# Fill projections of the second block's mixers: from eight plain 512-column groups to sixteen rounded 256-column groups

## The chip, the cores and the metric

One core of a Trainium2 chip runs one program. The metric is the device time of one execution in microseconds (us), the median of several runs. The core's engines are PE (matrix products), DVE (VectorE), ACT (ScalarE), POOL (GpSimd) and SP, whose queue issues every load here.

## The reference, cut to what matters

The program computes two blocks in sequence on 256 tokens of width 1024 in fp32: a first block of two layers with mixture-of-experts, then a second block of two layers. A layer of the second block is feed-forward, mixer, feed-forward. The mixer is where the change lies:

```
h = rms_norm_2(x, mix_norm[l])
(sb_q, sb_k, sb_v, mla_cq, mla_ckv, mla_kr, nsa_q, ck, cv, sk, sv, wk, wv,
 nsa_gate, merge_gate) = split(h @ w_in[l])
o_sb  = stick_breaking_attention(sb_q, sb_k, sb_v)
o_mla = mla_attention(mla_cq, mla_ckv, mla_kr, ...)
o_nsa = nsa_attention(nsa_q, ck, cv, sk, sv, wk, wv, nsa_gate, ...)
y = sigmoid(merge_gate) over the three branches, times o_branch @ proj_branch
x = x + y @ w_out[l]
```

Of `h @ w_in`, the columns `nsa_q` (512), `sk, sv, wk, wv` (512) and `merge_gate` (3072) are called the fill projections: 4096 columns, 16 MB of weights in each layer.

## The kernel before, in words

**Precision.** PE takes fp32 operands or operands rounded to fp32r. Most large products are made in three rounded products: an operand is split into a high part (ACT copies it to fp32r) and a low part (DVE subtracts the high part from the operand and writes fp32r); `mm3` (L852) then adds high x high, high x low and low x high. The fill projections are the exception: plain fp32 operands, one `T.matmul` each, which the profile shows as two matmul instructions.

**Slots.** Weights pass through a ring of 1 MB slots (`SLOT` = 2048 fp32 per partition). `load` (L688) takes the next slot in turn and waits until the piece that was there is free. In the second block six of the thirteen slots are lent to other tiles, and `lend(own[:-1])` (L833) leaves seven for the ring. A piece that is cut into high and low parts frees its slot when its low part is made; a fill piece, when it has been multiplied.

**The mixer's front.** `to_hT` turns the normalised rows and `scaled_hT` makes the high and low parts of h (in the arena); `whole_hT` (L2314) writes a third, plain fp32 copy to `hT`, for the fill projections. Then nine pieces are cut and multiplied: features 0 to 4, then pieces 5 and 6 (`sb_v`) and 7 and 8 (latent columns and gates). Between pieces 5 to 8 `compress` runs the products of the compression weights: four loads, two behind piece 5 and two behind piece 6. SP's order is: pieces 0 to 5, two compression loads, piece 6, two compression loads, pieces 7 and 8, `uq`, fill, `ukv`, fill and so on (L766 to L785).

**The fill stretch.** After the front, PE's program is written out by hand: `weave` (L107) takes steps of the attention streams in turn and puts a step of the generator `fillers` (L1560) behind each. There are three stages: A is stick-breaking attention with the preparation of the latent attention (`mla_prepare`); B is latent attention with the preparation and compressed branch of the sparse attention (`nsa_prepare`, `compressed`); C is its selected and windowed branches. Eight fill groups of 512 columns times two token tiles give sixteen passes through PSUM bank 7, each of four steps. ACT copies each pass out (`E.filled`), and PE begins the next pass behind it. ACT's program is woven in the same pattern; DVE's has no fill steps. Every engine runs its program in order.

**What depends on the fill.** The sparse attention's preparation waits for the first four passes; the merge gates for the last.

Of the kernel before, what the change touches and what calls it, by code (L numbers as in the profile page):

```python
# [15 lines left out]
P = 128  # L16
# [25 lines left out]
LENT = 6  # L42
LAST_SLOT = 13024
# [50 lines left out]
def run(steps):  # L94
    for _ in steps:
        pass
# [172 lines left out]
def build(nc, A, consts, n_col, n_row):  # L269
# [37 lines left out]

    busy_r = nc.alloc_sbuf_tensor_at("busy_r", [P, 512], F32R, offset=gates_at)
# [143 lines left out]
    mx.hT_high, mx.hT_low = a.take(KT, S, rounded=True), a.take(KT, S, rounded=True)  # L452
# [73 lines left out]
    E.hT_whole = Event(nc, "hT_whole", [(u, k) for u in (6, 9) for k in (0, 4, 5, 6, 1, 2, 3, 7)])  # L526
# [67 lines left out]
    E.fill = Event(nc, "fill", keys(2, 8, TT, 2))  # L594
    E.filled = Event(nc, "filled", keys(2, 8, TT))
# [51 lines left out]

    def turned_in(u, k):

        return (0, 1, 2, 3, 5, 6, 7, 0)[k] if u >= 5 else k % 4  # L650
# [28 lines left out]
    fill_cols = [C_NQ, C_SK] + [C_MERGE + br * D + n * 512 for br in range(3) for n in range(2)]  # L679
# [4 lines left out]
    def sync_program():  # L684
# [148 lines left out]
        lend(own[:-1])  # L833
# [10 lines left out]
    def tensor_program():  # L844
# [67 lines left out]
        def to_hT(u, between=None, after=lambda k: None):  # L912
# [6 lines left out]
            if u >= 5:  # L919
# [8 lines left out]
                T.wait_ge(*(E.hT_whole if u in norm_of_mix else E.hT_dve).at(u, 0))  # L928
# [589 lines left out]
        def mixer(l):  # L1518
# [3 lines left out]
            for n in range(10):  # L1522
# [5 lines left out]
                if n >= 4:  # L1528
                    T.wait_ge(*(E.mi_act.at(l, ("f", n - 4)) if n % 2 else E.mi_dve.at(l, ("f", n - 4))))
                elif n:  # L1530

                    T.wait_ge(*E.hT_whole.at(u, 3 + n))
# [20 lines left out]
            T.wait_ge(*E.hT_whole.at(u, KT - 1))  # L1553
# [6 lines left out]
            def fillers():  # L1560
                for n in range(8):
                    slots = [got["fill", l, n, s] for s in range(2)]
                    for t in range(TT):
                        if n + t:
                            T.wait_ge(*(E.filled.at(l, n, 0) if t else E.filled.at(l, n - 1, 1)))
                        for s, (slot, *landed) in enumerate(slots):
                            if t == 0:
                                T.wait_ge(*landed)
                            for k in range(4):
                                i = mm(psum[:, 7, :], hT[:, s * 4 + k, t * P:(t + 1) * P], slot[:, k * 512:(k + 1) * 512],  # L1570
                                       s + k == 0, s * 4 + k == KT - 1)
                                if k == 3:
                                    i.then_inc(*E.fill.inc(l, n, t, s))
                                if k % 2 and s + k < 4:
                                    yield
                        filled[0] += 1
                        yield
# [20 lines left out]
            for br in range(3):  # L1598
# [6 lines left out]
                if br == 1:  # L1605
                    T.wait_ge(*E.filled.at(l, 7, 1))
# [52 lines left out]
    def scalar_program():  # L1659
# [392 lines left out]
        def nsa_prepare(l, fill):  # L2052
            C.wait_ge(*E.filled.at(l, 1, 1))
# [17 lines left out]
        def compressed(l, fill):  # L2071
            for t in range(TT):
# [6 lines left out]
                yield  # L2079

        def mixer(l):
# [28 lines left out]
            def fillers():  # L2110
                for n in range(8):
                    for t in range(TT):
                        yield
                        yield
                        yield
                        C.wait_ge(*E.fill.at(l, n, t, 1))
                        dst = (mx.nq, mx.kv)[n][:, t, :] if n < 2 else mx.merge[:, (n - 2) // 2, t, n % 2 * 512:(n % 2 + 1) * 512]
                        af(dst, psum[:, 7, :], ACT.Copy).then_inc(*act.ev(E.filled, l, n, t))
                        filled[0] += 1
                        yield  # L2120
# [4 lines left out]

            fill = fillers()
# [57 lines left out]
    def vector_program():  # L2184
# [120 lines left out]
        def scaled_hT(u, high, low, scale):  # L2305
            for k in range(KT):
# [4 lines left out]
                if k == 0 and u in norm_of_mix:  # L2311
                    whole_hT(u, scale, (0,))
# [367 lines left out]
        def stick_breaking(l):  # L2680
            for n in range(4):
                yield
                V.wait_ge(*E.sb_z.at(l, n))
                tt(mx.sp, mx.sp, wide(K("strict"), 2), ALU.mult).then_inc(*dve.ev(E.sb_sp, l, n))
                yield
# [3 lines left out]
                tt(mx.z, psum[:, 2:4, 0:3 * P], wide(K("strict_add"), 2), ALU.add).then_inc(*dve.ev(E.sb_add, l, n))  # L2689
                yield  # L2690
# [124 lines left out]
        def nsa_prepare(l):  # L2815
            V.wait_ge(*E.filled.at(l, 1, 1))
# [55 lines left out]
        def compressed(l):  # L2872
# [3 lines left out]
            for t in range(TT):  # L2876
# [7 lines left out]
                tt(mx.E, mx.E, deep(stat[:, 0:8], 32), ALU.subtract).then_inc(*dve.ev(E.cs_dve, l, t, "sub"))  # L2884
                yield
# [11 lines left out]
                cp(mx.pT[0:32, :, :], psum[0:32, 4:6, :].rearrange("p b (h c) -> p (b h) c", h=4)).then_inc(*dve.ev(E.cs_dve, l, t, "pT"))  # L2897
                yield
# [4 lines left out]
        def mixer(l):  # L2903
# [4 lines left out]
            whole_hT(u, scale, (4, 5, 6))  # L2908
            pieces = cuts("mi", l, 9, False)
            for n in range(10):  # L2910
                if n % 2 == 0:
                    next(pieces)
                    if n == 0:
                        whole_hT(u, scale, (1, 2, 3, 7))
# [14 lines left out]

# [121 lines left out]
```

## Time and profile before

| | us |
|---|---|
| Median of 3 runs (2718.17 to 2720.91) | 2720.52 |
| Profiled execution: span on the core (the profile shows no other time of it) | 2716.4 |
| Front of the first mixer, from its first rounded product to the fill | 1470 to 1526 |
| Fill stretch, first mixer (A to about 1606, B to 1691, C to 1738) | 1526 to 1738 |
| Fill stretch, second mixer | 2243 to 2456 |

The runs lie 1.8 to 4.5 us above the profiled span, which is the time inside the execution that the profile covers. In the rows below, times in a timeline are us from the span's start; the brackets hold the engine's idle time just before and what released it.

### The profile page before, as it was taken

To read this page: it belongs to the slowest core of one execution; us is meant where nothing else is said; L and a number is where in the kernel's file an instruction comes from. 1 tells how busy PE (TensorE), PEld (TensorE's weight loads), DVE (VectorE), ACT (ScalarE), POOL (GpSimd) and SP (SyncE) were. 2 spreads that over 40 slices of the span, in tenths; PEclk is the share of its full clock that TensorE was granted. 3 is DMA by queue.
4 is the path that set the end of the run, shared out by engine and by line. 5 is a ranking of instruction groups with operands and counts; after the bars stand their busy time and mean duration, and the time that the engine had idled before them with its cause. 6 is when DMAs were issued, how large, how long until landed. Compare 5 with 4: busy or idle time off the path is not lost.

```text
span 2716.4 us, 28729 instructions
## 1 busy us (share of the span) xinstructions
PE 2304.8 (85%) x12062; PEld 1395.0 (51%) x12062; DVE 1089.4 (40%) x1748; ACT 808.6 (30%) x1180; POOL 1.2 (0%) x5
## 2 busy tenths in 40 slices
PE   7977766667787667766999998999999999899999
PEld 4532111113552111112888644678888885447887
DVE  3331000103741000103765534667667554446774
ACT  4321000002520000002444432544454444235542
POOL 0000000000000000000000000000000000000000
PEclk9999888988988988888999999999999999999999
DMA  9799999999459999999756522456566573225662
GB/s 379 300 369 421 422 421 421 422 421 352 169 220 422 421 422 421 421 421 359 198 186 171 171 93 78 139 147 191 190 171 187 191 202 104 78 78 161 173 192 79
DMA packets 329761, 705.23 MB, mean 260 GB/s; under 512 B 15873, under 2 KB 227073, under 8 KB 277280
## 3 DMA queue, kind: packets, MB, share of 16 engines
q1 hardware_dynamic: 329632, 703.40, 70.7%
q8 instruction: 95, 1.56, 0.2%
q14 instruction: 34, 0.28, 0.0%
HBM read 702.30 MB, written 1.05 MB: 259 GB/s over the span
## 4 chain that ended last, share of the span: by engine, by line
PE 62%; DMA 27%; DVE 7%; ACT 3%; issue 1%; SPq 1%; DVEq 0%; ACTq 0%
PE psum L846 59%; DMA ring<-in_moe_w_up 12%; DMA ring<-in_moe_w_down 8%; DMA ring<-in_moe_w_gate 7%; PE psum L850 2%; DVE arena L2186 2%; DMA arena<-in_ada_w 1%; ACT ring L1661 1%; ACT xn L1661 1%; DVE lent_r L2186 1%; SPq L695 0%; DVE arena L2197 0%; DVE arena L2503 0%; DVE ring L2503 0%; ACT arena L1661 0%
## 5 line engine op out<-in xcount | busy, mean ns | idle before, releaser
L846 PE MATMUL psum<-ring,arena 128*32 128x512 f32 (+1 forms) x3192 | 614.4, 681 | 246.3 <-DMA ring<-in_moe_w_up 81.4
L846 PE MATMUL psum<-lent_r 128*128 128x512 f32 (+1 forms) x3344 | 612.7, 346 | 3.0 <-DVE lent_r L2186 2.8
L846 PEld LDWEIGHTS psum<-lent_r 128*128 128x128 f32 x3344 | 526.1, 190 | 89.7 <-issue 6.9
L846 PEld LDWEIGHTS psum<-ring,arena 128*32 128x32 f32 (+1 forms) x3192 | 153.2, 129 | 696.2 <-issue 235.5
L2186 DVE TENSOR_TENSOR lent_r<-ring,lent_r 128x2048 fp32r<-128x2048 f32 (+1 forms) x161 | 351.8, 2186 | 204.7 <-ACT lent_r L1661 204.7
L1661 ACT ACTIVATE lent_r<-ring 128x2048 fp32r<-128x2048 f32 (+1 forms) x161 | 294.1, 1832 | 288.2 <-PE psum L846 213.2
L1661 ACT ACTIVATE arena<-psum 128x512 f32<-128x512 f32 (+2 forms) x103 | 55.4, 575 | 852.4 <-PE psum L846 795.6
L846 PE MATMUL psum<-ring,hT 128*128 128x512 f32 x512 | 245.5, 613 | 6.5 <-ACT ring L1661 5.1
L846 PE MATMUL psum<-lent_r,arena_r 128*128 128x512 f32 x1056 | 242.4, 392 | 0.0
L846 PE MATMUL psum<-arena 128*32 128x512 f32 (+6 forms) x664 | 196.8, 490 | 35.7 <-DVE ring L2503 11.2
L2186 DVE TENSOR_TENSOR arena<-psum,arena 128x512 f32<-128x512 f32 (+2 forms) x21 | 20.3, 978 | 515.3 <-PE psum L846 515.3
L846 PEld LDWEIGHTS psum<-lent_r,arena_r 128*128 128x128 f32 x1056 | 198.5, 188 | 43.1
L846 PEld LDWEIGHTS psum<-ring,hT 128*128 128x128 f32 x512 | 91.5, 193 | 102.3 <-issue 85.7
L2200 DVE TENSOR_REDUCE arena<-psum 128x512 f32<-128x1024 f32 x88 | 107.8, 1225 | 82.4 <-PE psum L846 82.3
L846 PE MATMUL psum<-arena_r,lent_r 128*128 128x512 f32 (+1 forms) x576 | 125.8, 379 | 3.2 <-DVE lent_r L2186 1.9
L2186 DVE TENSOR_TENSOR arena<-psum,gate_b 128x512 f32<-128x512 f32 x16 | 10.3, 686 | 269.7 <-PE psum L846 269.7
L846 PEld LDWEIGHTS psum<-arena 128*32 128x32 f32 (+4 forms) x664 | 70.6, 166 | 90.7 <-issue 27.1
L846 PEld LDWEIGHTS psum<-arena_r,lent_r 128*128 128x128 f32 x576 | 102.5, 190 | 25.4 <-DVE lent_r L2186 2.3
L2197 DVE COPY arena<-psum 128x256 f32<-128x256 f32 (+5 forms) x96 | 49.9, 528 | 153.4 <-PE psum L850 85.2
L2186 DVE TENSOR_TENSOR arena_r<-ring,arena_r 128x2048 fp32r<-128x2048 f32 (+1 forms) x38 | 82.8, 2179 | 70.6 <-ACT arena_r L1661 70.6
L1661 ACT ACTIVATE arena_r<-arena 128x256 fp32r<-128x256 f32 x88 | 36.7, 418 | 210.4 <-DVE arena L2186 210.4
L1661 ACT ACTIVATE ring<-psum 128x512 f32<-128x512 f32 (+3 forms) x84 | 47.0, 579 | 163.7 <-PE psum L846 121.5
(180 smaller groups left out, 1619.2 us busy)
## 6 DMA issues: line engine op xcount, KB each, us to landing
ring<-in_moe_w_gate SPq DMA_DIRECT2D x119, 1024.0 KB, 26.3
ring<-in_moe_w_up SPq DMA_DIRECT2D x119, 1024.0 KB, 26.1
ring<-in_moe_w_down SPq DMA_DIRECT2D x112, 1024.0 KB, 26.3
ring<-in_ffn_wi SPq DMA_DIRECT2D x176, 512.0 KB, 5.1
ring<-in_w_in SPq DMA_DIRECT2D x46, 1024.0 KB, 5.2
ring<-in_ffn_wo SPq DMA_DIRECT2D x44, 1024.0 KB, 4.9
ring<-in_ada_w SPq DMA_DIRECT2D x40, 1024.0 KB, 8.2
arena<-in_moe_w_gate SPq DMA_DIRECT2D x9, 1024.0 KB, 25.7
```

The costliest lines, as they stand in the source:

```text
L846: return T.matmul(out, lhsT, rhs, start=start, stop=stop, **kw)
L850: return T.transpose(out, in_, ident[0:k, 0:k])
L1661: return C.activation(out, a, f, **kw)
L2186: return V.tensor_tensor(out, a, b, op)
L2197: return V.tensor_copy(out, a)
L2200: return V.tensor_reduce(out, a, AX.X, op)
```

## The change

It gives the fill projections rounded operands in three products. The groups become sixteen of 256 columns; each covers both token tiles, in the two halves of bank 7, and again has four steps, now of twelve matmuls each. ACT makes the high part of group n + 1 into one of two buffers after the first of its four steps of group n; DVE makes the low part in place, in the group's own slot, in steps that are woven between its others, and PE waits for it. Group 0's parts are made ahead of `mla_prepare`. The high and low parts of h must now live through the fill stretch: the high part lies where the plain copy was, the low part and the two buffers for high parts take three slots from the ring, which has four left for the whole second block. `whole_hT` and its waits go.

```diff
+SPLIT = 3
+FILLS, FILL_W = 16, 256
...
-    mx.hT_high, mx.hT_low = a.take(KT, S, rounded=True), a.take(KT, S, rounded=True)
+    split_at = N_SLOT - LENT - SPLIT
+    mx.hT_high, mx.hT_low = hT_r, own_r[:, split_at, :].rearrange("p (k s) -> p k s", k=KT)
+    mx.fill_high = [own_r[:, split_at + 1 + n, :] for n in range(2)]
...
         def fill_loads(layer, i):
-            for h in range(2):
-                load(("fill", layer, i, h), E.fill.at(layer, i, 1, h), half_chunk(A["w_in_2"][layer], h, fill_cols[i], 512))
+            for n in (2 * i, 2 * i + 1):
+                load(("fill", layer, n), E.fill.at(layer, n), cols_chunk(A["w_in_2"][layer], fill_cols[n], FILL_W))
...
-        lend(own[:-1])
+        lend(own[:split_at])
...
-                T.wait_ge(*(E.hT_whole if u in norm_of_mix else E.hT_dve).at(u, 0))
+                T.wait_ge(*E.hT_dve.at(u, 0))
...
             def fillers():
+                for n in range(FILLS):
+                    w = (mx.fill_high[n % 2], rounded_slot(got["fill", l, n][0]))
+                    if n:
+                        T.wait_ge(*E.filled.at(l, n - 1))
+                    T.wait_ge(*E.fill_low.at(l, n))
                     for t in range(TT):
+                        tok = slice(t * P, (t + 1) * P)
+                        for k in range(KT):
+                            i = mm3(psum[:, 7, t * FILL_W:(t + 1) * FILL_W], (high[:, k, tok], low[:, k, tok]),
+                                    tuple(v[:, k * FILL_W:(k + 1) * FILL_W] for v in w), k == 0, k == KT - 1)
+                            if k == 3 or (k == 7 and t == 0):
+                                yield
+                    i.then_inc(*E.fill.inc(l, n))
+                    filled[0] += 1
+                    yield
...
+        def fill_high(l, n):
+            slot, *landed = got["fill", l, n]
+            C.wait_ge(*landed)
+            if n >= 2:
+                C.wait_ge(*E.fill.at(l, n - 2))
+            af(mx.fill_high[n % 2], slot, ACT.Copy).then_inc(*act.ev(E.fill_high, l, n))
...
             def fillers():
+                for n in range(FILLS):
+                    yield
+                    if n + 1 < FILLS:
+                        fill_high(l, n + 1)
+                    yield
+                    yield
+                    C.wait_ge(*E.fill.at(l, n))
...
+            fill_high(l, 0)
             fill = fillers()
             mla = mla_prepare(l, fill)
...
-        def whole_hT(u, scale, ks):
-            for k in ks:
-                ts(hT[:, k, :], psum[:, turned_in(u, k), 0:S], scale[:, k:k + 1]).then_inc(*dve.ev(E.hT_whole, u, k))
...
+        def fill_low(l, n):
+            slot = got["fill", l, n][0]
+            V.wait_ge(*E.fill_high.at(l, n))
+            tt(rounded_slot(slot), slot, mx.fill_high[n % 2].bitcast(F32), ALU.subtract).then_inc(*dve.ev(E.fill_low, l, n))
...
+            def fillers():
+                for n in range(1, FILLS):
+                    yield
+                    fill_low(l, n)
+                    yield
+                    yield
+                    yield
...
+            fill_low(l, 0)
+            fill = fillers()
             mla = mla_prepare(l)
             next(mla)
-            weave(iter(()), 0, (stick_breaking(l), STEPS_A[1]), (mla, STEPS_A[2]))
+            weave(fill, STEPS_A[0], (stick_breaking(l, fill), STEPS_A[1]), (mla, STEPS_A[2]))
```

DVE's weaves of stages B and C take the same generator, as ACT's and PE's do, and its `stick_breaking`, `nsa_prepare` and `compressed` call it at the places where ACT's do.

## Rows read from the trace of the kernel before

**Rows 1.** The page: span, and busy time of the tensor engine.
```profile
span 2716.4 us, 28729 instructions
PE 2304.8 (85%) x12062; PEld 1395.0 (51%) x12062; DVE 1089.4 (40%) x1748; ACT 808.6 (30%) x1180; POOL 1.2 (0%) x5
```

**Rows 2.** Windows, first mixer: busy us per engine, clock, DMA share, GB/s.
```profile
1470.00:1526.00 56.00, 55.05 (x476) 51.27 (x478) 31.56 (x41) 23.31 (x32) 0.00 (x0) 1.00 0.71 211
1526.00:1606.00 80.00, 76.89 (x300) 40.13 (x300) 29.32 (x66) 32.00 (x49) 0.00 (x0) 1.00 0.30 98
1606.00:1691.00 85.00, 72.17 (x317) 37.58 (x313) 40.43 (x132) 22.39 (x55) 0.00 (x0) 0.98 0.25 82
1691.00:1738.00 47.00, 41.75 (x258) 23.80 (x257) 26.96 (x107) 27.12 (x83) 0.00 (x0) 1.00 0.21 68
```

**Rows 3.** Windows of the fill stretch, both mixers.
```profile
1526.00:1738.00 212.00, 190.81 (x872) 101.51 (x870) 96.72 (x305) 81.50 (x187) 0.00 (x0) 0.99 0.26 85
2243.00:2456.00 213.00, 192.80 (x872) 102.56 (x873) 97.25 (x305) 81.76 (x190) 0.00 (x0) 0.98 0.26 85
```

**Rows 4.** Groups by form, 1526 to 1738: fill products (busy us, mean ns).
```profile
L846 PE MATMUL psum<-ring,hT 128*128 128x512 f32 x256 | 122.2, 610 | 3.2 <-ACT ring L1661 2.6 <-ACT arena L1661 0.7
```

**Rows 5.** Timeline of PE: start, duration, operation, count.
```profile
1476.29 28.77 PE L846 MATMUL psum<-arena_r 128*128 128x256 f32 x216
1506.87 5.73 PE L846 MATMUL psum<-arena_r 128*128 128x512 f32 x24
...
1573.69 3.60 PE L846 MATMUL psum<-ring,hT 128*128 128x512 f32 x8
```

**Rows 6.** Groups by form, 1440 to 1800: rounding one 128x2048 slot.
```profile
L2186 DVE TENSOR_TENSOR arena_r<-ring,arena_r 128x2048 fp32r<-128x2048 f32 x17 | 39.0, 2292 | 35.2 <-ACT arena_r L1661 35.2
L1661 ACT ACTIVATE arena_r<-ring 128x2048 fp32r<-128x2048 f32 x17 | 32.5, 1914 | 22.4 <-PE psum L846 22.4
```

**Rows 7.** Timeline of all engines around the compression products.
```profile
1504.98 1.96 PE L846 MATMUL psum<-ring,early_f 128*32 128x128 f32 x64
1505.15 1.91 ACT L1661 ACTIVATE arena_r<-ring 128x2048 fp32r<-128x2048 f32 x1 [1.91 <-PE psum L846]
...
1507.10 2.29 DVE L2186 TENSOR_TENSOR arena_r<-ring,arena_r 128x2048 fp32r<-128x2048 f32 x1 [1.53 <-ACT arena_r L1661]
...
1509.31 2.14 DVE L2186 TENSOR_TENSOR early_f<-ring,col_sb 64x240 f32<-64x240 f32 x4
...
1512.67 1.95 PE L846 MATMUL psum<-ring,early_f 128*32 128x128 f32 x64
```

**Rows 8.** DMA issues, 1440 to 1560: KB each, median us to landing.
```profile
ring<-in_w_in SPq DMA_DIRECT2D x13, 1024.0 KB, 6.2
...
ring<-in_w_in SPq DMA_DIRECT2D x2, 832.0 KB, 4.5
```

**Rows 9.** Timeline of all engines at the end of the rounded projections.
```profile
1524.70 0.83 ACT L1661 ACTIVATE ring<-psum 128x416 f32<-128x416 f32 x2 [3.39 <-PE psum L846]
...
1525.65 0.69 DVE L2186 TENSOR_TENSOR xn<-ring 128x512 f32<-128x512 f32 x1
```

**Rows 10.** Timeline of PE: first products of the latent attention.
```profile
1529.99 0.88 PE L850 MATMUL psum<-const_sb,ring 128*128 128x128 f32 x6 [1.36 <-DVE ring L2186]
```

**Rows 11.** Timeline of ScalarE: squares for the sparse attention.
```profile
1616.53 1.56 ACT L1661 ACTIVATE xn<-arena 128x1024 f32<-128x1024 f32 x2
```

**Rows 12.** Timeline of PE: after that preparation.
```profile
1638.62 2.57 PE L850 MATMUL psum<-const_sb,arena 128*128 128x128 f32 x16 [1.65 <-DVE arena L2197]
...
1655.62 0.66 PE L850 MATMUL psum<-const_sb,ring 128*128 128x128 f32 x4 [0.93 <-DVE ring L2186]
```

**Rows 13.** Timeline of PE: idle time and what follows.
```profile
1623.82 1.84 PE L846 MATMUL psum<-arena 96*128 96x128 f32 x8 [3.44 <-DVE ring L2503]
1625.45 4.63 PE L846 MATMUL psum<-ring,hT 128*128 128x512 f32 x8
```

**Rows 14.** Window just after that idle time.
```profile
1624.00:1627.00 3.00, 3.00 (x10) 2.12 (x11) 2.73 (x11) 2.44 (x8) 0.00 (x0) 0.52 0.28 107
```

More of the change, by code:

```diff
@@ L646, in parts, with rounded_slot @@
         return cut_bufs[st, c][(p + (st == "ff" and c % 2 == 0)) % 2]
+    def rounded_slot(slot):
+        return own_r[:, next(n for n in range(split_at) if slot_of[n] is slot), :]
     def turned_in(u, k):
@@ L2110, in fillers @@
             def fillers():
[L2111 to L2120, printed above, removed]
+                for n in range(FILLS):
[5 more added lines that the diff above has]
+                    C.wait_ge(*E.fill.at(l, n))
+                    out, c0 = ((mx.nq, 0), (mx.kv, 0), (mx.merge[:, 0], 0), (mx.merge[:, 0], 512), (mx.merge[:, 1], 0),
+                               (mx.merge[:, 1], 512), (mx.merge[:, 2], 0), (mx.merge[:, 2], 512))[n // 2]
+                    c0 += n % 2 * FILL_W
+                    af(out[:, :, c0:c0 + FILL_W], psum[:, 7, :].rearrange("p (t c) -> p t c", t=TT), ACT.Copy).then_inc(
+                        *act.ev(E.filled, l, n))
+                    filled[0] += 1
+                    yield
             def nsa_all():
@@ L2684, in stick_breaking @@
                 tt(mx.sp, mx.sp, wide(K("strict"), 2), ALU.mult).then_inc(*dve.ev(E.sb_sp, l, n))
+                next(fill, None)
                 yield
@@ L2689, in stick_breaking @@
                 tt(mx.z, psum[:, 2:4, 0:3 * P], wide(K("strict_add"), 2), ALU.add).then_inc(*dve.ev(E.sb_add, l, n))
+                next(fill, None)
                 yield
@@ L2813, in squeezed_key, with nsa_prepare @@
             cp(dup, wide(rr, 2)).then_inc(*dve.ev(E.cm_dve, l, "dup"))
-        def nsa_prepare(l):
-            V.wait_ge(*E.filled.at(l, 1, 1))
+        def nsa_prepare(l, fill):
+            next(fill, None)
+            V.wait_ge(*E.filled.at(l, 3))
             cos, sin = (K(n).rearrange("p (t d) -> p t d", t=TT) for n in ("cos64", "sin64"))
@@ L2870, in nsa_prepare, with compressed @@
             yield
-        def compressed(l):
+        def compressed(l, fill):
             E4 = mx.E.rearrange("p (b a) n -> p b a n", b=2)
@@ L2884, in compressed @@
                 tt(mx.E, mx.E, deep(stat[:, 0:8], 32), ALU.subtract).then_inc(*dve.ev(E.cs_dve, l, t, "sub"))
+                next(fill, None)
                 yield
@@ L2897, in compressed @@
                 cp(mx.pT[0:32, :, :], psum[0:32, 4:6, :].rearrange("p b (h c) -> p (b h) c", h=4)).then_inc(*dve.ev(E.cs_dve, l, t, "pT"))
+                next(fill, None)
                 yield
@@ L2946, in after @@
                     cut("mo", l, 0, n - 5)
-            weave(iter(()), 0, (attention(nsa_units, 12 + 12 * l, bufs=mx.bufs, after=after), 1))
+            weave(spaced(fill, SPACED), STEPS_C, (attention(nsa_units, 12 + 12 * l, bufs=mx.bufs, after=after), 1))
+            run(fill)
             o_low(0)
```

47 lines of the change are left out of this document (13 added, 34 removed).

## The prediction

> **What bounds the kernel now.** I read the page, then windows over the second block, then for one mixer the timelines of PE, DVE and ACT side by side. PE is the busy engine: 2304.8 of 2716.4 us [rows 1]. The change touches only the two mixers, so what counts is their front (1470 to 1526) and their fill stretch. In the front PE is busy 55.1 of 56 us; in the fill stretch it is busy 76.9 of 80 in stage A, 72.2 of 85 in B, 41.8 of 47 in C [rows 2]. Look at the other columns too: DVE and ACT are less than half busy in most stages, and the DMA share is 0.2 to 0.3. Both mixers look alike (212 and 213 us) [rows 3], so each term below is worked out on the first and counted twice. Within the stretch the fill products take 122.2 us of PE [rows 4]. They fill time in which the attention chains are on DVE and ACT; where PE still waits, as at the end of the sparse attention's preparation [rows 12], the chain is the bound and shorter fill work gives nothing.
>
> **The products.** Eight fill instructions of the old kind take 3.60 us, 0.45 each [rows 5]; a step is four of them, 1.80 us. A rounded product with 256 columns takes (28.77 - 5.73) / 192 = 0.120 us: of the 216 in that row 24 are 512 wide, which take 5.73 in the next row [rows 5]. A new step is twelve, 1.44 us. So 64 steps a mixer save 0.36 each, 23.0 us, if PE is the bound in every one. The weight loads are the same 128x128, in a stretch that keeps this pace, so I see no reason for a price above 0.120.
>
> **What is added.** Per mixer 16 high parts on ACT at 1.91 and 16 low parts on DVE at 2.29 [rows 6]: 31 and 37 us, in a stretch where ACT is busy 82 and DVE 97 of 212 [rows 3]. They would fit by sum. But both engines run in order, and each part stands in front of a link of a chain.
>
> **Front: four slots, +6.0 us.** With four slots each load waits for the load four places before it. Piece 7 is four behind the second compression load, which PE frees at 1504.98 + 1.96 = 1506.9 [rows 7]; before, it was seven behind and long there. Loads of this kind land 4.5 us (832 KB) to 6.2 us (1 MB) after issue [rows 8]; behind another just issued I take 5.4, so 1512.3. Then ACT makes the high part (1.91), DVE the low part (2.29), and DVE's next work in order is the compression's second sum (2.14), which PE waits for: 1512.3 + 6.4 = 1518.7 instead of 1512.67 [rows 7]. ACT's copy for the first compression is queued behind the same wait. With the two landings the term is 5.1 to 6.8. The other loads have time: SP reaches them with at least two pieces of PE work ahead, in the feed-forward parts too.
>
> **Start of stage A, +4.1 us.** ACT makes group 0's high part after the gates, at 1525.5 [rows 9], so to 1527.4; DVE waits for it and makes the low part to 1529.7, and only then begins the latent norms, which began at 1525.65 [rows 9]. PE's first latent product moves from 1529.99 [rows 10] to 1534.1. Group 0's first step ends in idle time. Bounds: 2.3 (the low part alone) and 4.2 (both).
>
> **Rest of stage A, -4.5 us.** 27 steps save 9.7. Against that I go through DVE's and ACT's programs in order, with the durations above: the low part of group 1 ahead of the first softplus mask costs PE 1.2 us, the high part of group 2 ahead of the first exponential 2.2, group 3's low part ahead of the second mask 0.8, group 4's high part ahead of the second exponential 0.5, and 0.5 for the rest: 5.2. Later pairs fall beside longer fill runs. Bounds: -9.7 (all hidden) and +6.3 (seven low parts, 16.0, all on the path).
>
> **Stage B, +6.3 us.** From ACT's squares at 1616.53 [rows 11] DVE works nearly without a gap until PE gets the turned queries and keys at 1638.62, and PE waits 1.65 us for it [rows 12]. The low parts of groups 8 and 9 are woven into exactly this run: +4.6. Group 10's low part stands ahead of the probabilities that PE waits 0.93 us for at 1655.62 [rows 12]: +2.3. Group 11's pair stands between the second compressed score and its probabilities, 4.2 us of which PE's steps cover 1.1: +3.1. Group 12's: +1.3. Sum 11.3; of the 24 steps some 14 still count (the other ten end in those waits): -5.0. Bounds: -8.6 (24 steps, all hidden) and +11.5 (five low parts, no step counting).
>
> **Stage C, -2.8 us.** Twelve steps, -4.3; two pairs, of which about 1.5 shows, since PE's waits in C are short and DVE has gaps beside them. Bounds -4.3 and +0.3.
>
> **The plain copy, -0.4 us.** The last turn no longer waits for one of eight small DVE instructions; the others ran beside PE.
>
> **Clock, +3.0 us.** After PE sat idle 3.44 us, eight old fill instructions took 4.63 instead of 3.60 [rows 5, 13], and the granted clock of that stretch was 0.52, the lower of the two levels [rows 14]. The changed kernel makes new gaps of this size or longer: in front of the second compression product, before the turned queries and keys, and one or two of 3 to 4 us in B. I charge two falls of 1.5 a mixer, the rest falling into waits. Bounds 0 and 7. The Trainium skill, "TensorE: Matmul & The Clock Gate", section "HAM oscillation", goes further: it says that gaps between groups of products bring the array back to half rate, so that a kernel with many waits loses more than the waits. By that rule this term would be that of rival 3 below; the trace agrees for the one gap shown.
>
> **Sum.** 6.0 + 4.1 - 4.5 + 6.3 - 2.8 - 0.4 + 3.0 = 11.7 us a mixer, 23.4 in all: from the profiled 2716.4 to 2739.8. The median of the runs is 4.1 above that span, so 2744. All lower bounds together give -31 (2689), all upper ones +71 (2792).
>
> **Rivals.**
> 1. Faster: the fill stays the bound. If DVE and ACT fit every part into their gaps, A, B and C save 22.6 (63 steps), less 6.0, 4.1 and plus 0.4: -12.9 a mixer, 2695. For it: PE's 76.9 of 80 in A, DVE's 40 of 85 in B [rows 2]. Against it: in B the parts stand inside a run without gaps. It decides at B's probabilities and turned keys: if PE waits for them no longer than before, this is right. Chance 0.17.
> 2. Four slots cost nothing. If piece 7 is there in time (loads land sooner on a quiet queue), 6.0 and one fall of the clock go: 4.2 a mixer, 2729. For it: the DMA share. Against it: the shortest landing row, 4.5 us [rows 8], and 6.4 of cutting make 10.9, where 5.8 lie between the two compression products [rows 7]. Chance 0.18.
> 3. More falls of the clock: four a mixer that all count, at 2.2 us, midway between the 1.5 taken and 3 (half of the 6.3 us that the work of rows 13 spans): 17.5 a mixer, 2756. For it: that gap and its clock [rows 13, 14]. Against it: most new gaps end in waits for DVE, where a slower PE before them costs nothing. Chance 0.14.
> 4. Even: A hides its parts (5.2) and B its last two pairs (4.4): 2.1 a mixer, 2725. For it: DVE's 29 of 80 in A [rows 2]. Against it: the parts stand ahead of links, not behind them. Chance 0.09.
> 5. It does not do what it says, if a rounded product costs more than 0.120 with the tokens as weights. The bound from above would be the old 0.45 for a quarter of the columns, which no row comes near; I give it no chance of its own.
>
> **How the numbers follow.** The forecast has 0.42; its own range is 2732 to 2756. What a measurement of this kernel can tell from no change is about 0.2%, 5.4 us. Faster: rival 1 and a rest, 0.18. Same: most of rival 4, 0.07. Slower: forecast, rivals 2 and 3, the rest of 4, 0.75. The range 2706 to 2766 takes in rivals 2, 3 and 4 and leaves out most of rival 1 and the upper bounds.
>
> **What would show it.** In the profile after: fill products of 128x256 near 0.120 us each (step saving right); PE idle 4 us or more, in two pieces, before the second compression product, with ACT's cut before it released by a DMA (front right; no such wait is rival 2); the first latent product 9.4 us behind the start of ACT's copies of the last projection instead of 5.3 [rows 9, 10]; stage B some 6 us longer and stage A, from that product, some 4.5 shorter. A fill stretch shorter than 200 us would make the prediction wrong.

## The result and the profile after

The change makes the kernel slower: 2764.51 us median (2754.76 to 2764.93, four runs) against 2719.35 for the kernel before beside it, ratio 1.0165 [1.0149, 1.0181]. The forecast was 2744 with a range of 2706 to 2766, slower. The sign and the range held, the range by 1.5 us; the forecast's own narrower range, 2732 to 2756, did not. The loss is 45 us where 24 were forecast.

The page after, the lines that answer to [rows 1]: PE works 11 us less in a span 47 us longer, so it stands still 58 us more.

```profile
span 2763.6 us, 30865 instructions
PE 2293.8 (83%) x13086; PEld 1517.5 (55%) x13086; DVE 1153.6 (42%) x1764; ACT 866.3 (31%) x1212; POOL 1.2 (0%) x5
```

The windows of the first mixer (front, A, B, C), against [rows 2]; then the fill stretch, against [rows 3]. Columns are the stretch and its length, then busy us of PE, PEld, DVE, ACT and POOL, the granted clock as a share of 2.4 GHz, DMA share and GB/s.

```profile
1470.00:1539.00 69.00, 58.29 (x487) 53.51 (x487) 28.84 (x33) 24.68 (x32) 0.00 (x0) 0.91 0.65 175
1539.00:1626.00 87.00, 77.32 (x535) 65.47 (x532) 48.06 (x75) 46.61 (x61) 0.00 (x0) 0.94 0.32 97
1626.00:1718.00 92.00, 69.68 (x496) 63.27 (x495) 53.15 (x137) 33.33 (x61) 0.00 (x0) 0.83 0.23 69
1718.00:1763.00 45.00, 38.71 (x355) 33.02 (x354) 30.88 (x109) 30.51 (x85) 0.00 (x0) 1.00 0.22 71
```

```profile
1539.00:1763.00 224.00, 185.71 (x1381) 161.76 (x1379) 132.09 (x321) 110.44 (x207) 0.00 (x0) 0.91 0.26 81
```

See the clock column: 0.98 to 1.00 before, now 0.91, 0.94 and 0.83 in three stages. Read the lengths from events, not from window edges. The table below takes the start of six marked PE instructions in every kernel's timeline: the turn of the normalised rows (zero), the second compression product, the first latent product, the first latent scores, the first scores of the sparse attention, and the unused products behind stage C. It gives the us between them in the first mixer, their sum, and the sum in the second mixer. The experiments are in it too. The table is finer than a difference of medians: the first mixer itself begins between 1461.4 and 1473.3 us in these executions, and at 1466.9 and 1462.0 in two whose programs are the same up to there (before; before, squares).

```
                      front  start      A      B      C     sum   2nd mixer
before                45.79  17.32  80.10  81.25  46.61  271.07   271.08
after                 55.14  22.93  78.36  92.90  44.85  294.18   294.66
four slots only       56.22  19.94  80.10  81.79  46.62  284.67   284.75
load order            46.51  28.95  78.01  91.74  44.85  290.06   287.69
 + group 0 early      46.29  23.10  76.75  92.84  44.84  283.82   284.37
fillers in B          55.01  23.04  78.44  88.45  44.84  289.78   294.83
no low parts          55.11  20.96  76.46  79.21  43.86  275.60   276.08
low parts on GpSimd   55.43  22.72  80.96  93.48  43.90  296.49   296.99
six slots             44.51  21.43  76.76  92.86  44.83  280.39   280.60
two products          55.32  23.71  72.05  89.33  41.78  282.19   281.11
combined              44.51  17.31  76.73  89.98  44.78  273.31   273.07
 + fillers            44.94  17.31  76.74  93.22  44.79  277.00   275.52
before, squares       45.65  17.31  80.10  78.95  46.61  268.62   269.70
combined, moved       44.49  17.31  76.75  82.24  44.82  265.61   265.62
```

Each mixer is 23.1 and 23.6 us longer, 46.7 of the 47.2 by which the span grew. It lies in the front (+9.4), the start (+5.6) and stage B (+11.7); A and C are 1.7 and 1.8 shorter.

**Front.** Timeline of all engines around the second compression product, against [rows 7]:

```profile
1505.80 1.95 PE L856 MATMUL psum<-ring,early_f 128*32 128x128 f32 x64
1508.30 5.68 SPq L705 DMA_DIRECT2D ring<-in_w_in  x4
1518.00 1.91 ACT L1665 ACTIVATE arena_r<-ring 128x2048 fp32r<-128x2048 f32 x1 [14.06 <-DMA ring<-in_w_in]
1519.94 2.29 DVE L2202 TENSOR_TENSOR arena_r<-ring,arena_r 128x2048 fp32r<-128x2048 f32 x1 [13.68 <-ACT arena_r L1665]
1520.12 0.63 PE L856 MATMUL psum<-const_sb,early_f 128*128 128x32 f32 x2 [6.58 <-ACT early_f L1665]
1524.26 3.47 PE L856 MATMUL psum<-ring,early_f 128*32 128x128 f32 x64 [3.50 <-DVE early_f L2202]
```

The links are those of the prediction: ACT waits for piece 7 by DMA, and behind it stand the copy that PE waits 6.58 us for and then the sum that it waits 3.50 us for. Only the landing is later, 9.7 us after the issue at 1508.30. The DMA view of 1490 to 1530 shows why (one figure for each us):

```profile
GB/s 170 300 218 208 142 112 381 408 158 8 39 183 286 221 197 122 0 0 119 272 222 221 203 230 333 342 337 389 179 20 0 0 0 0 0 0 0 86 347 361
```

The nineteenth figure is 1508. For five us the queue moves 203 to 272 GB/s: that is the second half of the compression weights, freed by the same product and issued just ahead of piece 7. Then piece 7 and 8 come at 333 to 389.

**Start.** The first latent product, and the two roundings ahead of it, against [rows 9, 10]:

```profile
1537.79 0.84 ACT L1665 ACTIVATE ring<-psum 128x416 f32<-128x416 f32 x2 [3.39 <-PE psum L856]
1538.53 1.90 ACT L1665 ACTIVATE own_r<-ring 128x2048 fp32r<-128x2048 f32 x1
1540.46 2.29 DVE L2202 TENSOR_TENSOR own_r<-ring,own_r 128x2048 fp32r<-128x2048 f32 x1 [1.83 <-ACT own_r L1665]
1542.86 0.69 DVE L2202 TENSOR_TENSOR xn<-ring 128x512 f32<-128x512 f32 x1
1547.19 1.54 PE L860 MATMUL psum<-const_sb,ring 128*128 128x128 f32 x6 [1.45 <-DVE ring L2202]
```

From ACT's copies to that product 9.4 us, as forecast (5.3 before). The product takes 1.54 instead of 0.88: the clock is at its lower level.

**Stage B.** The chain of waits after, four stretches of it: start, us, what. The four roundings stand in the chain itself.

```profile
1639.15 2.20 DVE own_r L2202
1641.35 0.61 DVE arena L2202
...
1651.58 0.43 DVE arena L2202
1652.04 2.29 DVE own_r L2202
...
1675.26 2.20 DVE own_r L2202
...
1690.69 1.90 ACT own_r L1665
1692.62 2.29 DVE own_r L2202
1694.91 0.42 DVE arena L2202 x2
```

They sum to 10.9 us. And the clock falls: windows of B.

```profile
1640.00:1645.00 5.00, 4.52 (x26) 4.31 (x24) 4.69 (x15) 2.07 (x7) 0.00 (x0) 0.66 0.01 3
1647.00:1650.00 3.00, 2.84 (x14) 2.85 (x15) 2.86 (x9) 1.69 (x2) 0.00 (x0) 0.50 0.74 257
1655.00:1665.00 10.00, 6.78 (x32) 6.09 (x33) 5.84 (x26) 1.91 (x5) 0.00 (x0) 0.66 0.00 0
1675.00:1685.00 10.00, 6.11 (x27) 5.12 (x25) 4.11 (x5) 1.79 (x3) 0.00 (x0) 0.53 0.00 0
1700.00:1705.00 5.00, 5.00 (x31) 4.45 (x31) 2.65 (x11) 0.39 (x1) 0.00 (x0) 0.51 0.00 0
```

With 1520:1525 and 1545:1550 (0.50 each) these are seven stretches in the first mixer, two in the front and start and five in B; the second mixer has six in B. Before there was one, in B [rows 14]. (Either kernel also has one at the turn of the normalised rows in the first mixer; it is not counted.) PE at the turned queries, against [rows 12], waits 3.94 us, then takes 3.68 for what took 2.57:

```profile
1658.22 3.68 PE L860 MATMUL psum<-const_sb,arena 128*128 128x128 f32 x16 [3.94 <-DVE arena L2213]
```

**Products.** Away from waits the pace is the forecast one: from the first start to the last lie three products, 0.36 us, 0.120 each [rows 5].

```profile
1632.20 0.28 PE L856 MATMUL psum<-own_r 128*128 128x256 f32 x1
1632.32 0.40 PE L856 MATMUL psum<-own_r,hT_r 128*128 128x256 f32 x2
1632.56 0.28 PE L856 MATMUL psum<-own_r 128*128 128x256 f32 x1
```

### The profile page after: what moved, and what is told of

Its sections match the earlier page's. It is cut to its first block, busy times and chain, and to the rows that moved or that the text cites. A ratio compares the mean times of both kernels' runs of the same rounds, so it can differ in the third digit from the quotient of the medians.

```text
span 2763.6 us, 30865 instructions
## 1 busy us (share of the span) xinstructions
PE 2293.8 (83%) x13086; PEld 1517.5 (55%) x13086; DVE 1153.6 (42%) x1764; ACT 866.3 (31%) x1212; POOL 1.2 (0%) x5
## 4 chain that ended last, share of the span: by engine, by line
PE 58%; DMA 27%; DVE 9%; ACT 4%; issue 1%; SPq 1%; DVEq 0%; ACTq 0%
PE psum L856 56%; DMA ring<-in_moe_w_up 11%; DMA ring<-in_moe_w_down 8%; DMA ring<-in_moe_w_gate 7%; PE psum L860 3%; DVE arena L2202 2%; DVE own_r L2202 1%; ACT ring L1665 1%; ACT own_r L1665 1%; DMA arena<-in_ada_w 1%; ACT xn L1665 1%; SPq L705 1%; DVE lent_r L2202 1%; DMA ring<-in_w_in 1%; DVE ring L2202 0%
## 5 line engine op out<-in xcount | busy, mean ns | idle before, releaser
L856 PE MATMUL psum<-own_r,hT_r 128*128 128x256 f32 x1024 | 215.7, 310 | 12.1 <-DVE own_r L2202 6.3
L856 PEld LDWEIGHTS psum<-own_r,hT_r 128*128 128x128 f32 x1024 | 173.7, 208 | 24.1 <-issue 7.9
L856 PE MATMUL psum<-own_r 128*128 128x256 f32 x512 | 152.5, 298 | 0.0
L856 PE MATMUL psum<-arena_r,lent_r 128*128 128x512 f32 x480 | 113.9, 398 | 3.1 <-DVE lent_r L2202 1.9
L856 PEld LDWEIGHTS psum<-own_r 128*128 128x128 f32 x512 | 106.5, 208 | 0.0
L856 PEld LDWEIGHTS psum<-arena_r,lent_r 128*128 128x128 f32 x480 | 90.9, 190 | 25.4 <-DVE lent_r L2202 2.3
L860 PE MATMUL psum<-const_sb,arena 128*128 128x128 f32 (+4 forms) x324 | 55.0, 310 | 59.2 <-DVE arena L2202 49.3
```

The source lines that it names most:

```text
L856: return T.matmul(out, lhsT, rhs, start=start, stop=stop, **kw)
L860: return T.transpose(out, in_, ident[0:k, 0:k])
```

## The experiments

The kernel before was measured beside each group of runs, with medians of 2715 to 2718 us; ratios are to it. On that scale the changed kernel's 1.0165 is about 2760. The edits are shortened, and the comments in them are added here.

**Four slots only** (on the kernel before)

```diff
-        lend(own[:-1])
+        lend(own[:4])
```

> The kernel before with one thing of the change alone: from the second block on four slots are taken in turn instead of seven; the fill projections stay as they were. Theory (the front's cost is the order of loads that four slots force: in the changed kernel the scalar engine's cut of the seventh piece waited 14.06 us for a load issued after both halves of the second compression load, and the second compression product came 10.8 us later): the second compression product about 10 us later than in [rows 7], the fill stretch's own loads may be late too (16 halves through four slots, up to 5 us a mixer), feed-forwards as before, together 20 to 30 us above the kernel before, about 2743. Rival (the front was lost to something else of the change, the token parts in other places): within 3 us of the kernel before, about 2720.

2744.71, ratio 1.0109 [1.0092, 1.0126]: 29 us, the upper end of the theory. Front +10.4, start +2.6 (at the lower clock the second compression product takes 3.64 for 1.95 and the products behind it 6.02 for 5.08), stages A and C unchanged: 13.6 us a mixer. The feed-forwards keep their times. More than half of the whole loss is the slots.

**Load order** (on the changed kernel)

```diff
-                piece("mi", layer, 5 + h, half_chunk(w, h, C_SBV, 512))
-                compress_loads(layer, h)
...
+            piece("mi", layer, 6, half_chunk(w, 1, C_SBV, 512))
+            piece("mi", layer, 7, *low_and_gates(w, 0))
+            compress_loads(layer, 1)
+            piece("mi", layer, 8, *low_and_gates(w, 1))
```

> The changed kernel with the seventh piece of the mixer's weights loaded ahead of the second pair of compression loads instead of behind it; nothing else. Theory (load order): the seventh piece then takes the slot that the fifth gives back at about 1499 and lands before 1507, the two idle times of TensorE in the front (6.58 and 3.50 us) go except some 1 to 2 us in which the second compression weights land, and so does the low clock at 1520 to 1525: front 8 to 10 us shorter and 1.5 of clock a mixer, in all 19 to 23 us below the changed kernel, about 2743. Rival (the loads only change places: the compression weights, issued at 1507, land as late as the seventh piece did, 8 to 10 us after issue): 0 to 8 us below, about 2760.

2751.18, ratio 1.0129 [1.0109, 1.0148]: 9 us below the changed kernel, near the rival. The second compression product starts 8.6 us earlier, and gives most of it back: its weights now come late, in two halves.

```profile
1513.55 1.08 PE L857 MATMUL psum<-ring,early_f 128*32 128x128 f32 x32 [1.94 <-DMA ring<-in_cmp_wv]
1519.12 1.94 PE L857 MATMUL psum<-ring,early_f 128*32 128x128 f32 x32 [4.50 <-DMA ring<-in_cmp_wv]
```

From 1508 to 1516 the queue moves 197 to 224 GB/s. So order alone does not do it: two megabytes at that rate, some 10 us, do not fit between two compression products.

**Group 0 early** (on the load order)

```diff
+                    fill_high(l, 0)          # ACT, ahead of the last projection's copy
...
-            fill_high(l, 0)
             fill = fillers()
```

(and the same move of `fill_low(l, 0)` on DVE)

> The last experiment's order of loads, and the first fill group's rounded and low parts made before the last token product's copies instead of behind the gates (one call moved on the scalar engine, one on the vector engine). Theory (the first latent product came 4.1 us later because the two roundings of group 0 stand in the chain from the compressed keys to it): another 4 us a mixer and the low clock at 1540 to 1550 (1.5) less, 8 to 11 us below the last experiment, about 2733. Rival (that chain hides them behind another wait, or the first group's load lands too late to round it so early): within 2 us of the last experiment, or above it.

2746.88, ratio 1.0106 [1.0088, 1.0125]; the medians differ by 4.3, less than the theory, with runs from 2736.94 to 2749.04. The events are clearer: the start is 5.9 us shorter in the first mixer and 4.7 in the second, and stage A begins at full clock. The two roundings were in the chain.

**Fillers in B** (on the changed kernel)

```diff
+                stay_busy({1: 14, 3: 9, 6: 13}.get(n, 0), 5)
                 yield
             T.wait_ge(*E.ns_dve.at(l, "roped"))
...
+                stay_busy(9, 6)
                 T.wait_ge(*E.cs_dve.at(l, t, "p"))
...
+                stay_busy(9, 6)
                 yield
```

> The changed kernel with products of zero use added on TensorE in front of its five longest waits of stage B (36 fp32r products of 512 columns in the first three, 9 before and 9 after each of the two turns of the compressed scores), in banks that nobody reads then; nothing else. Theory 1 (stage B is 11.9 us longer than before because four roundings stand in VectorE's chain, 2.20 + 2.29 + 2.20 and 1.90 + 2.29 of two engines, in sum 10.9; the lower clock costs only what the products on the chain took longer, 1.4 for the turned queries and about 1 behind them): 2 to 3 us a mixer less, about 5 in all, 2760. Theory 2 (the four falls of the clock make it longer, 2.2 each, as the prediction's third rival had it): 7 to 9 us a mixer less, about 2748. Theory 3 (the clock costs nothing there): no change, or some us more for products in the way.

2759.46, ratio 1.0161 [1.0146, 1.0176]: no difference in the median. The windows of B in the two mixers tell two stories:

```profile
1626.00:1718.00 92.00, 78.62 (x600) 68.25 (x598) 56.49 (x158) 36.31 (x73) 0.00 (x0) 1.00 0.26 80
2361.00:2457.00 96.00, 83.99 (x589) 73.96 (x589) 54.65 (x149) 34.25 (x64) 0.00 (x0) 0.91 0.23 68
```

In the first the clock never fell, and B was 4.45 us shorter. In the second it fell to 0.50 in spite of the fillers (2415 to 2425), and B was 1.8 longer. So the falls in B cost about 4.4 us in that mixer, more than theory 1 and less than theory 2, but these fillers don't buy it back reliably. Where the 4.45 lies can be read too: in the first mixer the turned queries come 32.66 us after the first latent scores with the clock up all the way, and 32.67 with two falls ahead of them. Those two cost nothing, since PE waits for DVE there; the other three make up the 4.45, about 1.5 each.

**No low parts** (on the changed kernel; leaves the low part of the fill weights out)

```diff
-                    w = (mx.fill_high[n % 2], rounded_slot(...))
+                    w = (mx.fill_high[n % 2], mx.fill_high[n % 2])
...
-            tt(rounded_slot(slot), slot, ...)
+            w = 64
+            tt(rounded_slot(slot)[:, 0:w], slot[:, 0:w], ...)
```

> The changed kernel with VectorE's low parts of the fill weights left out: it subtracts 64 columns instead of 2048, and the product with the low part multiplies the rounded part a second time, so that TensorE's work is the same. By the runs so far stage B grew by 11.7 us a mixer, of which 4.4 went where an added filler held the clock up. Theory (the rest is VectorE's roundings in its chain, 2.20 + 2.29 + 2.20 + 2.29, less what they hide behind): stage B 6 to 9 us a mixer shorter, the start of stage A 2 us, stage A and C as they were: 16 to 22 us below the changed kernel, about 2744. Rival (TensorE's products would have ended there at the same time anyway): 0 to 5 us below, about 2760.

2725.20, ratio 1.0038 [1.0025, 1.0052]: 35 us below the changed kernel, beyond the theory's 22. B is 13.7 us shorter, 2.0 less than before the change, with the same products. That is more than the 9.0 us of the four low parts, since the waits that they made and falls of the clock behind them go too (its clock in B is 0.91, not 0.83). In A the low parts cost little: 76.45 and 76.68 us without them, 78.00 and 77.91 in two mixers that make them and, like these, begin A with some 3 us at the lower clock. C is 1.0 shorter.

**Low parts on GpSimd** (on the changed kernel)

```diff
-                    fill_low(l, n)               # DVE's woven calls go
...
+        for l in range(2):
+            for n in range(1, FILLS):
+                slot = got["fill", l, n][0]
+                G.wait_ge(*E.fill_high.at(l, n))
+                G.tensor_tensor(rounded_slot(slot), slot, mx.fill_high[n % 2]..., op=ALU.subtract)
```

> The changed kernel with the low parts of groups 1 to 15 made by GpSimd, which has nothing else to do there, instead of VectorE (group 0 stays on VectorE); nothing is left out. Theory (the price is VectorE's time in its chain): if GpSimd takes under the 10 us that a group has in stages A and B, stage B 5 to 9 us a mixer shorter and nothing else: 10 to 18 us below the changed kernel, about 2750. Rival (GpSimd is slower than a group, or its reads slow VectorE's own operations): TensorE waits for low parts, and it comes out at the changed kernel's time or above it, to 2790.

2770.60, ratio 1.0198 [1.0179, 1.0218]: 10 us above the changed kernel, the rival. By the table 2.3 us of it lie in each mixer; 4.2 lie ahead of the first one, where the edit changes nothing, so what is shown is that nothing was gained. Its timeline, GpSimd and DVE together:

```profile
1644.39 4.53 POOL L3037 TENSOR_TENSOR own_r<-ring,own_r 128x2048 fp32r<-128x2048 f32 x1 [10.23 <-ACT own_r L1666]
...
1645.83 3.10 DVE L2211 SCALAR_TENSOR_TENSOR ring<-ring,arena 128x4 f32<-128x4 f32 x1
...
1657.10 0.77 DVE L2203 TENSOR_TENSOR arena<-arena,const_sb 128x256 f32<-128x256 f32 x2
1657.90 0.43 DVE L2203 TENSOR_TENSOR arena<-arena 128x256 f32<-128x256 f32 x1
1658.36 4.85 POOL L3037 TENSOR_TENSOR own_r<-ring,own_r 128x2048 fp32r<-128x2048 f32 x1 [9.45 <-ACT own_r L1666]
1658.37 5.12 DVE L2203 TENSOR_TENSOR arena<-arena,const_sb 128x256 f32<-128x256 f32 x2
```

A DVE pair that takes 0.77 us takes 5.12 when GpSimd has just begun, and one of four columns takes 3.10, until GpSimd's end. GpSimd is fast enough (4.6 us a group), but DVE stands still meanwhile: the 2.29 us became up to 4.35 on the same chain. The Trainium skill, "SBUF — State Buffer", section "SBUF: two separate sides", says that a VectorE operation with two inputs in SBUF and a GpSimd operation that reads SBUF share a pair of ports, and that whichever starts first holds it for its whole instruction. The trace agrees, with these durations.

**Six slots** (on the changed kernel)

```diff
-        lend(own[:split_at])
+        lend([n for n in own[:-1] if n != split_at])
...
+            order[:] = [n for n in order if n < split_at]     # behind the last token piece
...
+            order[2:2] = [split_at + 1, split_at + 2]         # behind the mixer's last load
```

> The changed kernel with six slots instead of four from the second block on, and four only from the last token piece of a mixer to its end: the two slots that hold the rounded fill weights are lent to the loads outside the fill. Theory (the front lost what it had loaded ahead: with four slots three megabytes fewer are there when it starts, and its compression loads move only 200 to 220 GB/s): the second compression product starts 8 to 9 us earlier, the front's low clock goes: 16 to 22 us below the changed kernel, about 2744. Rival (the number of slots is not what makes the seventh piece late, the order of loads alone is): 0 to 6 us below, about 2760.

2738.00, ratio 1.0081 [1.0060, 1.0102]: 22 us below, the upper end of the theory. The front is 44.51 us, 1.3 less than before the change; a mixer gains 13.8, what four slots alone had cost (13.6).

**Two products** (on the changed kernel; leaves out the low part of the tokens in the fill)

```diff
-                            i = mm3(...)
+                            mm(out, high[:, k, tok], w[0][:, cols], k == 0, False)
+                            i = mm(out, high[:, k, tok], w[1][:, cols], False, k == KT - 1)
```

> The changed kernel with two products a fill step instead of three (the low part of the tokens is left out of the fill; loads and roundings stay), 256 products of 0.12 us fewer a mixer, 30.7 us. Theory (stages A and C end on products, stage B on VectorE's chain, the front has none): eight groups of 1.9 us less in stage A and three in stage C, 15 to 21 us a mixer, little in B: 30 to 42 us below the changed kernel, about 2725. Rival 1 (the products bind all through, the prediction's first rival): 55 to 61 us below, about 2703. Rival 2 (other chains bind stage A as well): under 10 us a mixer, 2745 or more.

2730.93, ratio 1.0059 [1.0036, 1.0081]: 29 us below the changed kernel, just short of the theory's 30. A third of the fill's products less, 30.7 us of PE, is worth 12.0 and 13.6 in the two mixers; in the first, 6.3 in A, 3.6 in B, 3.1 in C, less 0.8 at the start. The theory had about 15 in A. The prediction's first rival, the products binding all through, falls: about two fifths of the products' time shows. It may be more, since the clock fell further in this run (0.79 in B, 0.83 in the changed kernel).

**Combined** (on the changed kernel: six slots, group 0 early, and)

```diff
+                    if n in (8, 9):
+                        fill_high(l, n + 2)      # ACT, right behind the copy of group n
...
+            fill_low(l, 10)                      # DVE, ahead of the third masking
...
+                if t:
+                    fill_low(l, 11)              # DVE, ahead of the second compressed scores
                 V.wait_ge(*E.cs_pe.at(l, t, "s"))
```

(and ACT's two squares ahead of stage B instead of behind group 6's copy)

> The changed kernel with what the runs so far point to, nothing left out: six slots outside the fill; group 0's two roundings before the last token product's copies; in stage B the rounding of groups 10 and 11 moved to where VectorE waits for the compressed scores (the scalar engine rounds them right after it has copied groups 8 and 9); and the squares of the turned queries and keys, for which VectorE waited 5.5 us behind a fill group's copy, taken before stage B. Theory (VectorE's chain sets stage B; GpSimd has shown that a rounding costs what it blocks of it): from 2738 with six slots alone, group 0 minus 3, groups 10 and 11 minus 4 to 6, squares minus 4 to 5 a mixer, about 2714, level with the kernel before. Rival (stage B's second half falls back on the products, and the gained microseconds are waited for there): 2725 to 2735.

2720.94, ratio 1.0016 [1.0007, 1.0026]: between theory and rival. Front, start, A and C are at or below the times before the change. In B the first part is as hoped (the turned queries come 30.4 us after the first latent scores, 32.7 in the kernel after), but PE then stands still 5.65 us for a masking on DVE. Its chain of waits shows DVE behind the moved rounding:

```profile
1642.63 1.91 ACT own_r L1673
1644.56 0.04 DVE own_r L2211
1644.60 2.17 issue
1646.77 0.94 DVE ring L2522 x8
1647.71 0.04 issue
1647.75 6.30 PE psum L864 x36
```

**Combined, with fillers**

```diff
+                stay_busy({3: 9, 6: 9}.get(n, 0), 5)
```

(and those at the compressed scores, as above)

> The last kernel with unused products on TensorE before its waits in stage B (9 fp32r products of 512 columns each at two places ahead of the turned queries and keys, and before and after each turn of the compressed scores). Theory (falls of the clock cost 4.4 us a mixer there, as the first mixer showed when filled): 3 to 8 us below the last kernel, about 2708. Rival (the products come late into TensorE's order, as in the second mixer of the run with them): within 3 us of it.

2730.83, ratio 1.0037 [1.0022, 1.0051]: slower than without them, outside both. B is 3.2 and 2.3 us longer, though its clock is higher in the first mixer (0.93, 0.87 without them). There the first turned compressed scores still come 0.45 us sooner after the first latent scores; the loss lies behind, with four runs of unused products of 2.2 to 2.3 us in PE's order. Where PE is late already, a filler is work on the path.

**Squares ahead, in the kernel before**

```diff
-            af(xn[:, :, 0:512], mx.nq, ACT.Square)       # in nsa_prepare, and the second one
...
+            af(xn[:, :, 0:512], mx.nq, ACT.Square)       # ahead of stage B's weave
             weave(fill, STEPS_B[0], ...
```

> The kernel before (none of the change) with the squares of the turned queries and keys taken before stage B instead of behind a fill group's copy. It asks how much of the last kernels' gain is this move and not the change. Theory (stage B hangs on VectorE's chain, which waited 6.0 us for them at 1612.23): 4 to 6 us a mixer, about 2706. Rival (TensorE's fp32 fill products end stage B in the kernel before): 0 to 3 us a mixer, about 2713.

2716.32, ratio 0.9998 [0.9988, 1.0008]: no difference that can be told. B is 2.3 and 1.4 us shorter, 3.7 in all, near the rival.

**Combined, one rounding moved**

```diff
-            fill_low(l, 10)                      # ahead of the third masking
...
+                fill_low(l, 10 + t)              # behind it, ahead of the compressed scores
```

> The kernel of the run with six slots, group 0 early, groups 10 and 11 moved and the squares ahead, with one call moved: VectorE makes the low part of group 10 behind the third attention unit's masking instead of ahead of it. There VectorE waited for the scalar engine's rounding of group 10 (1642.63 to 1644.54) and held the masking to 1646.77, for which TensorE stood idle 5.65 us. Theory (that wait is the whole of the 9 us by which the stretch from the turned queries to the first turned compressed scores was longer than before): masking 5 us earlier, 4 to 5 us a mixer, about 2711, below the kernel before. Rival (the rounding only moves to the compressed scores behind it): within 2 us of 2721.

2707.54 (2700.23 to 2709.95), ratio 0.9965 [0.9951, 0.9978]: faster than both kernels, by 10 us than the one before. One call of 2.3 us moved is worth 7.7 and 7.5 us in the two mixers. Group 10's low part now lies for the most part in DVE's wait for the compressed scores: PE has these done at 1640.76, the low part ends at 1641.35 (DVE, against [rows 6]).

```profile
1635.37 0.16 DVE L2219 SCALAR_TENSOR_TENSOR ring<-ring,arena 128x4 f32<-128x4 f32 x1
1639.06 2.29 DVE L2211 TENSOR_TENSOR own_r<-ring,own_r 128x2048 fp32r<-128x2048 f32 x1 [3.53 <-ACT own_r L1673]
```

## Why the prediction was right, and which terms were too small

Per mixer, forecast and measured (from the table; clock apart):

```
                     forecast  measured
front and plain copy     5.6      9.4
start of stage A         4.1      4.1
rest of A               -4.5     -3.4    (A in the runs without a low clock at its start)
stage B                  6.3      7.2    (11.65 less 4.45)
stage C                 -2.8     -1.8
clock                    3.0      7.6    (1.5 + 1.6 + 4.45)
sum                     11.7     23.1
```

- **Pace, start, B's roundings: right.** 0.120 us a product; the start to a tenth; the two low parts in B's DVE run moved the turned queries by 4.1 us relative to the first latent scores (forecast 4.6), and the pair of group 11 shows whole in the chain. The sum of B hides an offset: without low parts B is 2.0 us shorter than before, where the shorter steps were to give 5.0 (at a clock of 0.91 in that run, 0.98 before), and the low parts cost 13.7 (falls included) where 11.3 were forecast.
- **Rest of A, and C: near.** The low parts cost 1.2 to 1.5 us in A and 1.0 in C (the run without them); about 2.0 and 1.5 were forecast. ScalarE's high parts stay in every run, so what they cost is not shown, and neither is what the shorter steps give by themselves.
- **Front: the failed size.** "Behind another just issued I take 5.4" took the landing of one load from a median over many. What was just issued was a megabyte of compression weights that moves at little over half the rate of the others, so it was 9.7. By itself the slots' term is 10.4 us (the run with four slots), where 6.0 were forecast; the other -1.1 goes with the plain copy, for which -0.4 was forecast. The step's mechanism, its links and its place were right, and the first experiment has it alone. The mean share of the DMA engines that the prediction held up for its second rival says nothing of what stands in the queue at one moment.
- **Clock: the failed count.** Two falls were charged, seven came in the first mixer, and five of them counted: two in the front and start, three in B from the turned queries on. The two ahead of these fell into waits, as the prediction said of the rest. The price of 1.5 was right. The chance of 0.14 went to more falls (2756), and the clock is the largest part of what was missed, 4.6 of 11.4 us a mixer. The Trainium skill, "TensorE: Matmul & The Clock Gate", section "HAM oscillation", whose rule is that gaps between groups of products send the array back to half rate each time, spoke for it. With 1.5, 1.6 and 4.45 us the trace agrees in kind. In rival 3's terms the count was five and the price 1.5, not four and 2.2. The 4.45 rests on one mixer of one profiled execution, and the second did not repeat it. What bears it out are the mixers whose stage B is the same program: at a granted clock of 0.83 to 0.84 it takes 92.8 to 93.2 us (five mixers of three kernels), at 0.85 to 0.87 91.7 (three mixers); the one with fillers, at 1.00, takes 88.45.
- **Rivals.** Rival 1 falls with the run of two products, rival 2 with that of four slots; rival 4 with B above, where the last pairs were not hidden. That the measured time still lies in the stated range is in part luck: the two terms that failed, front and clock, failed the same way and the measured time came to within 1.5 us of the upper end.

What stays open: how far roundings and clock in B can be told apart, since the runs without the one also had less of the other; and what ScalarE's high parts cost.

## What to carry to other kernels

When buffers are taken from a ring, price the loads that then stand in the queue ahead of the late one, at the rate that the trace shows for that kind of load, and not by a median landing; and lend the buffers back wherever their new owner doesn't need them (22 us here). Work that fits an engine by busy share still costs its full length, and the falls of the clock behind it, if it is put into that engine's run on the chain: look for the place where the engine waits for someone, and check what the work queued behind it owes to others. Placed so, with two slots lent back and the squares moved, the same rounding that had cost 45 us came out 10 us ahead; the squares alone, on the kernel before, gave 2.3 and 1.4 us in stage B and no difference in the medians.

## What the hardware showed that was not expected

- Loads that fill 64 partitions at a time (the compression weights, two loads of 512 KB for each slot) move 197 to 224 GB/s in the run with the other order, the loads behind them in the kernel after 333 to 389. The Trainium skill, "SBUF — State Buffer", section "Door 1: The DMA port swizzle", gives 196 GB/s for a megabyte into 64 partitions and 328 into 128, since half the partitions reach half the ports; the trace agrees in size. No run separates this from the loads' 512-byte rows.
- GpSimd's subtraction of 128x2048 takes 4.6 us, twice DVE's 2.29, and a DVE operation with two inputs in SBUF that starts beside it waits for its end (5.12 for 0.77). The four DVE operations that read PSUM (0.42 each at 1644.33 to 1645.37) went on undisturbed.
- Unused products on PE, 4.45 us better in one mixer, made the same stage 1.8 worse in the other and 3.2 and 2.3 worse in the combined kernel. Two stretches at the lower clock that lay ahead of a wait for DVE cost nothing (32.67 us to the turned queries with them, 32.66 without).
